# An eight-core decoder layer: where tile 1's rows are cast, the order of the first loads, and the last subtile in three column parts

**Profile.** One profiled execution on the slowest core, in us unless ns is written; L12 is line 12 of the kernel. 1 busy time (PEld: TensorE's weight loads), 2 busy tenths in 40 slices (PEclk: granted clock), 3 DMA queues, 4 the chain that ended last, 5 costly groups with the idle time before them and its releaser, 6 DMA issues.

```text
span 1693.4 us, 28034 instructions; the slowest of 8 cores (1690.3 to 1693.4 us)
## 1 busy us (share of the span) xinstructions
PE 1663.8 (98%) x7898; PEld 754.9 (45%) x8055; DVE 948.3 (56%) x1290; ACT 735.7 (43%) x1535; POOL 532.5 (31%) x902
## 2 busy tenths in 40 slices
PE   8989999999999999999999999999999999999998
PEld 3434444444444444444444444444444444444443
DVE  3445463645545554627737647557377385574672
ACT  4435353544535353525515425335255253352451
POOL 4130414132221304234414424334144143342440
PEclk9999999999999999999999999999999999999999
DMA  9981230404040312678922120120211201201201
GB/s 163 166 215 48 51 100 18 133 1 150 1 131 20 93 58 51 125 122 213 164 63 63 26 92 9 38 88 1 63 63 26 79 21 39 88 1 50 76 1 50
DMA packets 102118, 125.28 MB, mean 74 GB/s; under 512 B 66000, under 2 KB 66256, under 8 KB 101968
## 3 DMA queue, kind: packets, MB, share of 16 engines
q1 hardware_dynamic: 86064, 92.81, 18.3%
q0 software_dynamic: 15616, 30.41, 11.7%
q10 hardware_dynamic: 288, 0.26, 0.1%
HBM read 96.21 MB, written 41.94 MB: 82 GB/s over the span
## 4 chain that ended last, share of the span: by engine, by line
PE 97%; issue 1%; DMA 1%; ACT 0%; DVE 0%; SPq 0%; POOL 0%; POOLq 0%; ACTq 0%; DVEq 0%
PE ps L485 35%; PE ps L348 27%; PE ps L402 18%; PE ps L389 6%; PE ps L457 3%; PE ps L462 3%; PE ps L380 2%; PE ps L360 1%; PE ps L439 1%; DMA s_X<-x 0%; DMA s_nT<-s_xsb 0%; PE ps L411 0%; SPq L953 0%; PE ps L422 0%; DVE s_xsb L661 0%
## 5 line engine op out<-in xcount | busy, mean ns | idle before, releaser
L485 PE MATMUL ps<-s_hnT,s_W 128*128 128x512 bf16 x2759 | 605.9, 379 | 3.0
L776 DVE SCALAR_TENSOR_TENSOR s_tmp<-ps,s_cst,s_tmp 128x511 f32<-128x511 f32 x704 | 478.1, 742 | 117.6 <-POOL s_tmp L915 102.3
L348 PE MATMUL ps<-s_nT,s_W 128*128 128x512 bf16 x2072 | 469.3, 381 | 8.5 <-DMA s_nT<-s_xsb 4.5
L485 PEld LDWEIGHTS ps<-s_hnT,s_W 128*128 128x128 bf16 x2816 | 275.5, 98 | 332.3
L624 ACT ACTIVATE s_tmp<-ps,s_cst 128x512 f32<-128x512 f32 x352 | 241.1, 687 | 223.5 <-PE ps L485 215.2
L348 PEld LDWEIGHTS ps<-s_nT,s_W 128*128 128x128 bf16 x2112 | 203.7, 98 | 261.9 <-issue 25.8
L907 POOL TENSOR_TENSOR s_actT<-s_tmp,s_tmp 128x512 bf16<-128x512 f32 x176 | 224.3, 1275 | 126.6 <-ACT s_tmp L611 126.6
L747 DVE TENSOR_TENSOR s_tmp<-ps,s_tmp 128x512 f32<-128x512 f32 x128 | 87.6, 691 | 199.8 <-PE ps L457 171.6
L866 POOL TENSOR_TENSOR s_mergedT<-s_tmp,s_tmp 128x512 bf16<-128x512 f32 x64 | 102.6, 1603 | 223.9 <-DVE s_tmp L747 223.9
L599 ACT ACTIVATE s_tmp<-ps,s_cst 128x512 f32<-128x512 f32 x128 | 87.1, 687 | 177.6 <-PE ps L348 177.5
L504 ACT ACTIVATE s_tmp<-s_X 128x1024 bf16<-128x1024 f32 x32 | 33.8, 1057 | 252.5 <-DVE s_X L785 252.5
(11 more groups left out here) (81 smaller groups left out, 1317.6 us busy)
## 6 DMA issues: line engine op xcount, KB each, us to landing
s_X<-x SPq DMA_DIRECT2D x32, 512.0 KB, 8.0
h<-s_X SPq DMA_DIRECT2D x32, 512.0 KB, 2.7
s_X<-h SPq DMA_DIRECT2D x32, 512.0 KB, 8.0
out<-s_X SPq DMA_DIRECT2D x32, 512.0 KB, 2.6
s_W<-wst POOLq DMA_DIRECT2D x24, 512.0 KB, 12.5
s_W<-wst POOLq DMA_DIRECT2D x12, 768.0 KB, 35.9
hn<-s_xsb SPq DMA_DIRECT2D x32, 256.0 KB, 2.5
s_W<-wres POOLq DMA_DIRECT2D x2, 1024.0 KB, 66.9
```

The source lines that it names most:

```text
L348: ins = pe.matmul(bank(key), ap[:, kc * 128:(kc + 1) * 128], nT[:, kc, :], start=kc == 0, stop=kc == 7)
L485: ins = pe.matmul(bank(key), W[:, m, kc * 128:(kc + 1) * 128], hnT[:, kc, :], start=kc == 0, stop=kc == 7)
L776: dve.scalar_tensor_tensor(out=a[:, lo:T], in0=bank(("up", t, m))[:, 0:T - lo], scalar=cc(C_FW + m * 3 + kk), in1=a[:, lo:T], op0=ALU.mult ...
```

**Timings so far.**

| | us |
|---|---|
| median of 3 runs | 1696.75 |
| lowest of them | 1695.05 |
| profiled execution, its own time | 1695.14 |
| its span, slowest core (core 4) | 1693.4 |
| its span, fastest core (core 6) | 1690.3 |
| TensorE busy, core 4 | 1663.8 (98%) |
| VectorE, ScalarE, GpSimd busy | 948.3, 735.7, 532.5 |

**Task.**

```python
xn = rms_norm(h, mix_norm)
q, k, v, cb, cc, cx, ga, gc = split(xn @ w_in + b_in)
attn = sliding_window_attention(q, k, v, sinks)            # window 128, 8 heads, 2 kv heads
conv = cb * causal_depthwise_conv(cc * cx, conv_w)
merged = sigmoid(ga) * (attn @ w_attn_branch) + sigmoid(gc) * (conv @ w_conv_branch)
h = h + merged @ w_out
hn = rms_norm(h, ffn_norm)
gate, val = split(causal_depthwise_conv(hn @ w_up, ffn_conv_w))
h = h + (silu(gate) * val) @ w_down
out = rms_norm(h, final_norm)
# rms_norm(x, g) = x * rsqrt(mean(x*x) + 1e-5) * g
```

**Patch.** It has four parts.

1. Tile 1's four casts stand ahead of all eight additions of tile 0's w_out sums on VectorE.
2. The start: ScalarE's queue loads only the eight columns of norm weights that `nT` needs; masks and identity go on SyncE's queue behind two rows of x, the other constants behind all four. VectorE's scaling into `nT` waits for those eight columns instead of all constants (its order among the other instructions stays). On GpSimd one weight load instead of two stands between the second and the third root, one between the third and the fourth. Three warming matmuls instead of five follow the last turned row.
3. The last sum of the last row is made in two parts of 256 columns, each with a bank of its own; with the first half of 512 columns that makes three parts, which are added and squared one by one. GpSimd adds the three partial sums of squares and then takes the power.
4. The last row is multiplied with the final norm weights into the scratch tiles `tmp` before the root is there, and then scaled by the root, columns 0 to 511 on ScalarE (which also issues their store), 512 to 1023 on VectorE (store by SyncE).

```diff
-                warm((2, 2, 2, 5)[s])
+                warm((2, 2, 2, 3)[s])
...
+            def down_last(q):
+
+                key = ("dd", L, 3, 1 + q)
+                bank_free(pe, key)
+                for j in range(22):
+                    ap, n = w_down(j)
+                    ins = pe.matmul(bank(key)[:, 0:256], actT[:, j, 384:512], ap[:, 512 + q * 256:768 + q * 256],
+                                    start=j == 0, stop=j == 21)
+                ins.then_inc(full(key)[0], 1)
...
+            def square_last():
...
+                    act.activation(out=tmp[5 - i % 2][:].bitcast(BF16)[:, 0:hi - lo], in_=X[:, k, lo:hi], func=AF.Square,
+                                   scale=1.0 / 32.0, accum_out=ssl[:, i:i + 1]).then_inc(sq_done, 1)
+                act.wait_ge(rs_done, n_row("o", L, 3))
+                act.wait_ge(gx_done, 3)
+                act.activation(out=X[:, k, 0:512], in_=tmp[0][:], func=AF.Copy, scale=rs[:, 11:12]).then_inc(la_done, 1)
+                act.wait_ge(la_done, 1)
+                act.dma_start(out=out_d[S_TOK - 128:S_TOK, 0:512], in_=X[:, k, 0:512]).then_inc(la_out, 16)
...
-            act.dma_start(out=cbf[:], in_=cbf_d).then_inc(cbf_in, 16)
-            act.dma_start(out=cst[:], in_=cst_d[:, 0:C_G1]).then_inc(cst_in, 16)
+            act.dma_start(out=cst[:, C_GM:C_G1], in_=cst_d[:, C_GM:C_G1]).then_inc(gm_in, 16)
...
+            def rows_last():
...
+                    dve.tensor_tensor(out=X[:, k, lo:hi], in0=bank(key)[:, 0:hi - lo], in1=X[:, k, lo:hi],
+                                      op=ALU.add).then_inc(dd_done, 1)
...
+                    dve.tensor_tensor(out=tmp[lo // 512][:, lo % 512:lo % 512 + hi - lo], in0=X[:, k, lo:hi], in1=G1[:, lo:hi],
+                                      op=ALU.mult).then_inc(gx_done, 1)
...
+                dve.tensor_scalar(out=X[:, k, 512:1024], in0=tmp[1][:], scalar1=rs[:, 11:12], scalar2=0.0,
+                                  op0=ALU.mult, op1=ALU.add).then_inc(fin_done, 1)
...
                 if t == 0:
                     dve.wait_ge(g1_in, 16)
+                    for s in range(NSUB):
+                        x_rows(1, s)
                 for s in range(NSUB):
-                    if t == 0 and s == 3:
-                        x_rows(1, 2)
-                        x_rows(1, 3)
                     wout(t, s)
-                    if t == 0 and s < 2:
-                        x_rows(1, s)
...
             load_mixer(0)
+            root("x", 0, 2)
             load_mixer(1)
-            root("x", 0, 2)
-            load_mixer(2)
             root("x", 0, 3)
-            for n in range(3, len(MIX_LOADS)):
+            for n in range(2, len(MIX_LOADS)):
                 load_mixer(n)
...
-            for s in range(NSUB):
-                load_x(0, s)
+            load_x(0, 0)
+            load_x(0, 1)
+            sp.dma_start(out=cbf[:], in_=cbf_d).then_inc(cbf_in, 16)
+            load_x(0, 2)
+            load_x(0, 3)
+            sp.dma_start(out=cst[:, 0:C_GM], in_=cst_d[:, 0:C_GM]).then_inc(cst_in, 16)
```

More of the change, by code:

```diff
@@ L494, in tensor_program @@
                     for hh in range(2):
-                        down(t, s, hh, range(22))
+                        if t == L and s == 3 and hh == 1:
+                            down_last(0)
+                            down_last(1)
+                        else:
+                            down(t, s, hh, range(22))
         def scalar_program(act):
@@ L633, in scalar_program @@
                 for s in range(NSUB):
+                    if t == L and s == 3:
+                        square_last()
+                        break
                     act.wait_ge(dd_done, 8 * t + 2 * s + 2)
@@ L682, in wout @@
                                       op=ALU.add).then_inc(h_done, 1)
[L684 to L688 removed]
+            for s in range(NSUB):
+                if s < 2:
+                    dve.wait_ge(rs_done, n_row("x", 0, s))
+                    dve.wait_ge(x_in[s], 16)
+                    dve.tensor_scalar(out=xsb[s][:], in0=X[:, s, :], scalar1=rs[:, s:s + 1], scalar2=0.0,
+                                      op0=ALU.mult, op1=ALU.add).then_inc(x0v_done, 1)
+                else:
+                    x0_turned(s - 2)
+            x0_turned(2)
+            x0_turned(3)
             dve.wait_ge(cst_in, 16)
             dve.wait_ge(cbf_in, 16)
[L691 to L695 removed]
             for t in range(ntiles):
@@ L781, in vector_program @@
                     dve.wait_ge(h_in[k], 16 * (turn + 1))
+                    if t == L and s == 3:
+                        rows_last()
+                        break
                     for hh in range(2):
@@ L930, in gpsimd_program @@
                 for s in range(NSUB):
-                    root("o", t, s)
+                    if t == L and s == 3:
+                        root_last()
+                    else:
+                        root("o", t, s)
         def sync_program(sp):
@@ L984, in store_out @@
                 r0 = t * T + s * 128
-                sp.dma_start(out=out_d[r0:r0 + 128, :], in_=X[:, k, :]).then_inc(o_out[k], 16)
-            for s in range(NSUB):
-                load_x(0, s)
+                lo = 512 if t == L and s == 3 else 0
+                sp.dma_start(out=out_d[r0:r0 + 128, lo:D], in_=X[:, k, lo:D]).then_inc(o_out[k], 16)
+            load_x(0, 0)
[4 more added lines that the diff above has]
+            sp.dma_start(out=cst[:, 0:C_GM], in_=cst_d[:, 0:C_GM]).then_inc(cst_in, 16)
             for t in range(ntiles):
```

53 lines of the change are left out of this document (44 added, 9 removed).

**Effect.** The edit hardly moved the run time (-0.33%).

| | before | after |
|---|---|---|
| median, us | 1696.31 (9 runs) | 1691.04 (9 runs) |
| lowest, us | 1695.05 | 1688.74 |
| own time of the profiled execution | 1695.14 | 1691.94 |
| longest span in it | 1693.4 (core 4) | 1690.4 (core 6) |

The ratio is 0.9967, with an interval of 0.9956 to 0.9978: 5.6 us less (3.7 to 7.5), which is no change at the 2% of the verdict. Executions in which a whole die ran at a lower clock are left out of the ratio, though not of the medians of the table; without them the medians are 1696.20 and 1690.48. The forecast was 1688.4.

A forecast was written before the change was run, and what follows sets the result against it. TensorE, busy 98%, bounds the kernel; only start, stop and tail change. Core 4: 1693.4 - 6.65 - 1.5 = 1685.2; core 0, then slower: 1691.2 - 2.8 - 0.2 - 1.5 = 1686.7, plus 1.7 gives 1688.4; range 1684.5 to 1692.5.

The forecast's parts named there:

- the likeliest case: Whole kernel: no held first root parts but one, clock stays up, tail -1.5 us; 1685.5 to 1690, chance 0.62.
- held roots: Rival before tile 1: both parts of GpSimd's root held at each step; 1689.5 to 1693, chance 0.21 including clock loss.
- the other half: Same rival, before tile 1: a 2.30 us DMA issue adds up to 1 us, returning half clock up to 2.5 us.
- the strict reading: Tile 1's casts: VectorE keeps GpSimd's root out for the cast's whole length, giving a step of 2.3 us.
- The step that failed: Before tile 1: last cast's end to first projection, covering issue, transfer and wake, takes 3.72 us, applied to core 4 too.
- a wait under 1.2 us and full clock on all cores: Sign of being right: TensorE's wait ahead of tile 1 under 1.2 us, granted clock 1.00 there, on all cores.
- 6.65 for the stop: Core 4, between tile 0 and tile 1: start 4.15 us earlier plus 2.5 us of half-clock loss avoided.
- The start: Kernel's beginning: first projection 0.7 to 1.8 us earlier, mostly taken back by later limits; counted 0.2 us, ends 0 and 0.8.
- The forecast's other limit: Tile 1's rows keep their time however early TensorE comes, so a start gain lands in the last transposed row's wait.
- The tail: Behind the last matmul: shorter addition, square and scaling give -1.56 us, matmuls +0.1; sum -1.5, ends 1.0 and 2.2.
- Sums too late: Rival before tile 1: a late x row stalls VectorE's casts, leaving TensorE no free bank; 1695 and up, chance 0.04.

The follow-up runs named there:

- e10_after: The changed kernel measured once more, nothing edited, beside the kernel before on the same chip: 1691.62 us, ratio 0.9960.
- e7_roots: The changed kernel with tile 1's first cast on VectorE waiting until the fourth root is made: 1697.97 us, ratio 0.9986 to the kernel before.
- p1_rows: The kernel before with only tile 1's four casts moved ahead of all additions: 1692.38 us, ratio 0.9971.
- e4_pad12: The changed kernel with twelve already satisfied waits on SyncE ahead of tile 1's first transposing DMA: 1690.28 us, ratio 0.9962 to the kernel before.
- e5_late: The changed kernel with SyncE's stores of tile 0's h rows held until tile 1's fourth transposed row landed: 1693.98 us, ratio 0.9959 to the kernel before.
- e9_pe24: The changed kernel with 24 satisfied waits instead of one at TensorE's start, lengthening its program: 1691.17 us, ratio 0.9960 to the kernel before.
- p2_start: The kernel before with only the new start (constants' queues, order of weight loads and roots, three warming matmuls): 1697.2 us, ratio 1.0003.
- e8_no_start: The changed kernel with the start of the kernel before, casts first and three-part tail kept: ratio 0.9951 to the kernel before, from three executions.
- e11_no_start: The changed kernel with the start of the kernel before, repeated on another chip: 1691.66 us, ratio 0.9960 to the kernel before.

**Why the prediction was right and where it was wrong.**

**The size of the gain.** The forecast was made against one profiled execution, 1695.14, which turned out 1.2 us below the median of nine, 1696.31; that makes 1.2 of the 2.6 us by which 1691.04 misses 1688.4. The other 1.4 are the gain: 6.7 forecast, 5.3 between the medians (5.6 by the ratio). The ratio's interval, 3.7 to 7.5 us, holds both, and the second measurement of the changed kernel (e10_after, 0.9960, 6.8 us) lies on the forecast. The time fell in the range, 1684.5 to 1692.5, but not in the likeliest case, 1685.5 to 1690: it lies in the rival *held roots*, 1689.5 to 1693, to which the prediction gave 0.21. That the range held it is owed to the width that this rival had given it.

**Which half of that rival.** Not the held roots. The casts step 1.94 us on core 6, once 2.33 on cores where the second square came late, as the likeliest case had it (it put the 2.3 us on core 0; it came on cores 2 to 5 and 7), and the fourth cast ends at 109.23 on core 0 (111.1 forecast), 110.81 on core 4 (109.7 forecast). It was the other half, named there with both of its prices: a DMA issue like the 2.30 us of the earlier trace rows, and half clock behind a gap of some 2 us.

The held power itself is shown. The earlier trace rows had it once; here it stands behind every overlapping cast, 1.45 us instead of 0.55, and e7_roots takes it away. That agrees with the Trainium skill, SBUF — State Buffer, "Who interferes with whom", by which a VectorE instruction with two SBUF inputs keeps out a GpSimd instruction that reads SBUF; but most steps took 1.94 us and not the 2.3 of the strict reading, since GpSimd's first short part came ahead of the cast.

**The step that failed** is "From the end of the last cast to the first projection is, on core 0, ... 3.72 us", used as one number for all cores. After, it is 3.24 us on core 4, 4.45 on core 7 and 5.98 on core 6. The constant held an issue of 1.25 us and a landing after 3.2; core 6 had 2.85 and 5.6. The forecast of a wait under 1.2 us and full clock on all cores therefore came true on six of eight: cores 6 and 7 waited 2.81 and 1.34, and core 6 lost 1.4 us at half clock. The row that contradicted the constant was in hand: core 4's third issue of 2.30 us, which had a 16 KB and an 8 KB fetch beside it. It was taken as an accident of that core, worth a rival; but some core of eight draws it again and again (2.21 us in p1_rows, 2.03 in e4_pad12, 3.34 in e5_late, 3.20 in e10_after). The metric is the slowest of eight. Without core 6 the longest span of the profiled execution is 1687.4 and its time about 1688.9 (the time is 1.5 us above the longest span here). A second thing stood in no term of the sum: w_out's end was taken as fixed on each core, and it is what spreads most, 111.3 to 114.2 in this execution and 113.3 to 118.8 in those of e10_after and e9_pe24, where taking the long fourth issues away left the time as it was.

**The second fault is of the same kind.** Core 0 and core 4 stood for all eight. With the stop gone both are in the faster half (1684.6 and 1686.2), and the slowest is a core that was not looked at.

**Why the wait's removal is worth only part.** On core 4, the slowest of before, the forecast was 8.2 us for everything (6.65 for the stop, 1.5 for the tail); it went from 1693.4 to 1686.2, 7.2 us. The first projection of tile 1 came 3.5 us earlier (117.55 to 114.05) and not 4.15, since w_out ended 0.56 us later. On core 0 it was 6.6 us, against 4.5 forecast. Six cores gained 5.0 to 8.7 us, core 7 3.9, and core 6 none (1690.3 and 1690.4). The maximum over the cores fell by 3.0 in the profiled executions.

**The start** was costed at 0.2 us, for the right reason: the first projection starts 1.7 us earlier in the mean (0.7 to 1.8 forecast), and waits for weights return it (1.26 us at 32.6 on core 6). w_out starts at 97.4 to 100.2, before at 97.8 to 100.4. p2_start, e8_no_start and e11_no_start put it at nothing. That the weight stream is what takes it back is read from the waits; no run made the stream faster. The forecast's other limit, a gain lost in the wait for the last row, is in p2_start too, where that wait grew by 0.7 us in the mean.

**The tail**: 1.7 us shorter from last addition to end, 1.6 forecast. The two parts of 256 columns take 4.97 us where 512 took 4.91, so 0.06 us more and not 0.1; the 3 ns a matmul behind that 0.1 stood on no row. ScalarE's scaling took 0.72 and not 0.63, and since its store lands last (1689.8 on core 6, SyncE's 1689.2), these 0.1 us count.

**Sums too late**, the rival of the other side, did not come: the additions start at 110.83 on core 6, 6.0 us ahead of the first projection. On cores 1, 4, 5 and 7 the trace names VectorE's additions as the releaser of waits of 0.4 to 1.3 us. On core 7 the bank was free by 111.5 while the fourth row landed at 115.0, so there the wait was the DMA's; its name in the row is the one that came last by the profile's inference.

**What stays open**: why an instruction fetch holds the issue of a transposing DMA and delays its landing, whose the 8 KB block is, and why the 16 KB fetch falls at different times on different cores and in different executions. No run changed when w_out ends by itself.

**What to carry to other kernels.**

A gap between two engines that crosses a DMA is not a constant: read it on every core, and for a time that is the slowest of eight take the longest that any core shows in any of its like issues, not the value of two cores. Before removing a held 1 us on GpSimd or VectorE, ask how much later it makes the last instruction that others wait for: in e7_roots the casts ran without a stall, ended later, and cost 5 us. A gain ahead of a weight stream that is already just in time was worth nothing here. And look at what sets the slowest core once the wait is gone: here the spread of w_out's end over the cores is wider than the wait that was left.

**What the runs showed of the hardware.**

- A transposing DMA of 128x1024 bf16 takes SyncE 1.21 to 1.27 us to issue when no instruction fetch runs beside it (208 of 208), and 1.35 to 3.34 us in 61 of 104 cases where one does; where the fetch begins within the first 0.73 us of the issue, in 57 of 62.
- With no fetch in flight the row lands 2.7 to 2.8 us after the start of its issue (97 rows of the kernels with the three-part tail). A row with a held issue landed after up to 5.6 us, and one with an unheld issue and a 16 KB fetch in flight after 6.0.
- Instructions came in blocks of 16 KB on q8, 1.15 MB over the program, 64 bytes for each instruction of TensorE in the trace, and in blocks of 8 KB on q14 for the other four engines together. With 23 more instructions at TensorE's start the 16 KB block stood 5.9 to 8.2 us ahead of w_out's end on five cores, where it had stood 2.4 to 2.8 ahead on six.
- In the changed kernel a power of 128x1 on GpSimd that starts inside a cast on VectorE takes 1.45 us instead of 0.55.
- A matmul with 256 moving columns takes 4.97 / 44 = 113 ns, its weight load hidden: half of the 512-column one (4.91 / 22 = 223 ns).
